# Sums of squares as two rounded matmuls, with remainders made by GpSimd

## The edit

The squares of both halves of the first norm and of the first half of the second norm are rounded to float32r by ScalarE (`sqa_hi`, `sqb_hi`), GpSimd subtracts the rounded value from the square (`sqa_lo`, `sqb_lo`), and TensorE sums both with two float32r matmuls into the same bank instead of one float32 matmul. The second half of the second norm stays as it was. GpSimd does its subtraction at the head of a product's weight work, two products after the square's slot. `ssb` of the first half goes from slot 34 to 36, `ssa` from slots 61 and 63 to 64 and 66, and the reciprocals of the first norm from slots 63 and 70 to 68 and 71.

```diff
@@ -110,17 +110,18 @@
 TR_AT = [(8, 9), (13, 14), (18, 19), (23, 24), (28,), (33,), (37,), (41,)]
 PV_AT = [11, 16, 21, 26, 30, 35, 39, 43]
 DVT_AT = (0, 3)
-SSB_AT = (34, 50)
+SSB_AT = (36, 50)
 CLIPB_AT, SQB_AT, OVERB_AT, ROOTB_AT, FINB_AT = (30, 46), (31, 47), (42, 51), (45, 53), (47, 54)
 GATEB_AT, MULB_AT = (10, 13), (11, 14)
 F_AT = (10, 12)
 F_SCALE_AT = (10, 15)
 LEV_AT = [18, 23, 28, 32, 37, 41, 45, 48]
 PAIR_AT = [s + 1 for s in LEV_AT[1:]]
-VT_AT, KT_AT, ST_AT, O_AT, SSA_AT = (21, 26), (50, 51), (53, 54), (56, 57), (61, 63)
-CLIPA_AT, SQA_AT, OVERA_AT, ROOTA_AT, FINA_AT = (58, 59), (59, 60), (63, 70), (73, 73), (75, 76)
+VT_AT, KT_AT, ST_AT, O_AT, SSA_AT = (21, 26), (50, 51), (53, 54), (56, 57), (64, 66)
+CLIPA_AT, SQA_AT, OVERA_AT, ROOTA_AT, FINA_AT = (58, 59), (59, 60), (68, 71), (73, 73), (75, 76)
 GATEA_AT, MULA_AT = (25, 28), (26, 29)
 GATEA_0, MULA_0 = (30, 33), (31, 34)
+LOW_LEAD = 2
 SUM_HIGH_AT = {16: M6, 20: M5, 24: M7, 28: M4}
 SUM_LOW_AT = {17: M6, 21: M5, 26: M7, 30: M4}
 EVICT_AT = {19: (2, 0), 23: (2, 1), 27: (3, 0), 29: (3, 1)}
@@ -129,6 +130,15 @@
 GATE_SUM_AT = [4 * ROUND_SLOTS + e for e in (12, 13, 23, 24, 27, 30, 33, 38)]
 GATE_AT = 4 * ROUND_SLOTS + 43
 PIECES = [(0, 2), (2, 4), (4, 8)]
+
+
+def squares_low(n):
+
+    out = []
+    for h in range(HEADS):
+        out += [("a", h, e) for e in range(2) if n == (ROUND_SLOTS * h + SQA_AT[e]) // 2 + LOW_LEAD]
+        out += [("b", h, 0)] * (n == (ROUND_SLOTS * (h + 1) + SQB_AT[0]) // 2 + LOW_LEAD)
+    return out
 
 
 def units(m):
@@ -253,6 +263,10 @@
         va_tok = block_at("va_tok", 46)
         p0 = [block_at(f"p0_{n}", 47 + n) for n in range(2)]
         p1 = block_at("p1", 49)
+        sqa_hi = block_at("sqa_hi", 41, 1, F32R)
+        sqa_lo = block_at("sqa_lo", 37, 1, F32R)
+        sqb_hi = block_at("sqb_hi", 49.5, 0.5, F32R)
+        sqb_lo = block_at("sqb_lo", 54, 0.5, F32R)
         at = block_at("at", 50)
         gate_b = block_at("gate_b", 51)
         oa = block_at("oa", 52)
@@ -386,6 +400,8 @@
         s_sqb = sem("s_sqb")
         s_clipa, s_clipb = sem("s_clipa"), sem("s_clipb")
         s_sqa = sem("s_sqa")
+        s_sqah, s_sqal = sem("s_sqah"), sem("s_sqal")
+        s_sqbh, s_sqbl = sem("s_sqbh"), sem("s_sqbl")
         s_rva, s_rvb = sem("s_rva"), sem("s_rvb")
         s_rta, s_rtb = sem("s_rta"), sem("s_rtb")
         s_oah = sem("s_oah")
@@ -694,8 +710,21 @@
                 pool.wait_ge(s_wq[j // 2][2 * (j % 2) + kh], 16)
                 split(v, 0, w_raw[j // 2][2 * (j % 2) + kh])
             first_sum(2)
+            def square_low(kind, h, e):
+
+                if kind == "a":
+                    pool.wait_ge(s_sqah, 2 * h + e + 1)
+                    pool.tensor_tensor(part(sqa_lo, e), part(k, e), part(sqa_hi, e).bitcast(F32),
+                                       ALU.subtract).then_inc(s_sqal, 1)
+                else:
+                    pool.wait_ge(s_sqbh, h + 1)
+                    pool.tensor_tensor(sqb_lo[:, :], sig[:, :], sqb_hi[:, :].bitcast(F32),
+                                       ALU.subtract).then_inc(s_sqbl, 1)
+
             for g in range(2, GROUPS):
                 for m in range(PROD):
+                    for kind, h, e in squares_low(PROD * g + m):
+                        square_low(kind, h, e)
                     weights(g, m)
                 if g + 1 < GROUPS:
                     first_sum(g + 1)
@@ -836,11 +865,19 @@
                         if cc > 0:
                             last = pe.matmul(dst, st[:, (cc - 1) * P:cc * P], q[:, cs], start=False, stop=True)
                 elif name == "ssa":
-                    pe.wait_ge(s_sqa, 2 * h + n + 1)
-                    last = pe.matmul(by[:, :], ones[:, :], k[:, n * HALF:(n + 1) * HALF], start=True, stop=True)
+                    pe.wait_ge(s_sqah, 2 * h + n + 1)
+                    pe.matmul(by[:, :], ones[:, :].bitcast(F32R), part(sqa_hi, n), start=True, stop=False)
+                    pe.wait_ge(s_sqal, 2 * h + n + 1)
+                    last = pe.matmul(by[:, :], ones[:, :].bitcast(F32R), part(sqa_lo, n), start=False, stop=True)
                 elif name == "ssb":
-                    pe.wait_ge(s_sqb, 2 * h + n + 1)
-                    last = pe.matmul(bx[:, :], ones[:, :], (sig, p1)[n][:, 0:HALF], start=True, stop=True)
+                    if n:
+                        pe.wait_ge(s_sqb, 2 * h + 2)
+                        last = pe.matmul(bx[:, :], ones[:, :], p1[:, 0:HALF], start=True, stop=True)
+                    else:
+                        pe.wait_ge(s_sqbh, h + 1)
+                        pe.matmul(bx[:, :], ones[:, :].bitcast(F32R), sqb_hi[:, :], start=True, stop=False)
+                        pe.wait_ge(s_sqbl, h + 1)
+                        last = pe.matmul(bx[:, :], ones[:, :].bitcast(F32R), sqb_lo[:, :], start=False, stop=True)
                 last.then_inc(s_unit[name], 1)
 
 
@@ -1349,6 +1386,9 @@
                 for h, e in recurrence(m, SQA_AT):
                     act.wait_ge(s_clipa, 2 * h + e + 1)
                     act.activation(part(k, e), part(k, e), ACT.Square, scale=DOWN).then_inc(s_sqa, 1)
+                    act.wait_ge(s_sqa, 2 * h + e + 1)
+                    act.wait_ge(s_unit["o"], 2 * h + 2)
+                    act.activation(part(sqa_hi, e), part(k, e), ACT.Copy).then_inc(s_sqah, 1)
                 for h, e in recurrence(m, ROOTA_AT):
                     act.wait_ge(s_rva, 2 * h + e + 1)
                     act.activation(part(rms, e), part(rms, e), ACT.Sqrt).then_inc(s_rta, 1)
@@ -1356,6 +1396,10 @@
                     act.wait_ge(s_clipb, 2 * h + e + 1)
                     t = (sig, p1)[e][:, 0:HALF]
                     act.activation(t, t, ACT.Square, scale=DOWN).then_inc(s_sqb, 1)
+                    if e == 0:
+                        act.wait_ge(s_sqb, 2 * h + 1)
+                        act.wait_ge(s_comb, row_no(h, 4) + 1)
+                        act.activation(sqb_hi[:, :], t, ACT.Copy).then_inc(s_sqbh, 1)
                 if m in SUM_HIGH_AT:
                     e = SUM_HIGH_AT[m]
                     if e == M6:
```

## What the kernel has to compute

```python
def rms_norm(x, gain):
    xf = x.astype(jnp.float32)
    xf = xf * lax.rsqrt(jnp.mean(xf * xf, axis=-1, keepdims=True) + RMS_EPS)
    return (xf * gain.astype(jnp.float32)).astype(x.dtype)
...
        o_a = hgrn2_chunked(hq.reshape(B, S, HG_HEADS, HG_KEY_DIM).astype(f32), k_in,
                            hi.reshape(B, S, HG_HEADS, HG_VAL_DIM).astype(f32), log_f)
        o_a = rms_norm(o_a, hg_norm_gain[l].reshape(HG_HEADS, HG_VAL_DIM))
...
        o_b = diff_attention(dq.reshape(B, S, DIFF_HEADS, 2, DIFF_HEAD_DIM),
                             dk.reshape(B, S, DIFF_HEADS, 2, DIFF_HEAD_DIM),
                             dv.reshape(B, S, DIFF_HEADS, 2 * DIFF_HEAD_DIM), lam)
        o_b = rms_norm(o_b, diff_norm_gain[l].reshape(DIFF_HEADS, 2 * DIFF_HEAD_DIM)) * (1.0 - lam_init)
```

## Where the time went without the edit

| what | value |
|---|---|
| time, median of 3 runs (877.6, 878.0 and 879.42) | 878.0 us |
| span of the profiled execution (its own time is not listed apart) | 876.5 us |
| PE, TensorE matmul: busy | 837.7 us, 96% |
| ACT, ScalarE: busy | 471.5 us, 54% |
| POOL, GpSimd: busy | 476.7 us, 54% |
| DVE, VectorE: busy | 609.5 us, 70% |
| matmuls of `ssa` (L840): 16 records, two for each of the 8 units | 8.6 us |
| GpSimd's idle time ahead of the weights' remainders (L647), up to ScalarE's `w_hi` | 249.1 us |
| mean granted TensorE clock | 0.993 of full speed |

### Profiler output for the unedited kernel

How to read it: one execution, slowest core, us unless ns; L and a number is a source line. 1 busy time by engine, 2 the same in 40 slices (tenths; PEclk the granted TensorE clock), 3 DMA queues, 4 the chain that set the end, 5 groups by cost and what they waited for, 6 DMA issues and landing times. The chain is left out here.

```text
span 876.5 us, 13099 instructions
## 1 busy us (share of the span) xinstructions
PE 837.7 (96%) x4781; PEld 661.6 (75%) x4781; DVE 609.5 (70%) x712; ACT 471.5 (54%) x861; POOL 476.7 (54%) x363
## 2 busy tenths in 40 slices
PE   2799899999999999999999999999999999999997
PEld 2578687777877777876777777778788888887885
DVE  3888863798694897776887857996401265697775
ACT  7677333876345776436855437754454641333452
POOL 6053665455564545563454654666778712236884
PEclk9999999999999999999999999999999999999999
DMA  9912011102110120120121013151211561202222
GB/s 322 353 39 61 1 49 49 49 1 73 49 49 25 49 70 4 49 73 17 32 73 34 17 49 121 51 166 49 73 48 54 208 207 48 85 25 97 97 96 96
DMA packets 75586, 68.11 MB, mean 78 GB/s; under 512 B 3652, under 2 KB 65156, under 8 KB 75524
## 3 DMA queue, kind: packets, MB, share of 16 engines
q1 hardware_dynamic: 75408, 67.25, 23.9%
q10 hardware_dynamic: 116, 0.03, 0.0%
HBM read 58.88 MB, written 8.39 MB: 77 GB/s over the span
## 5 line engine op out<-in xcount | busy, mean ns | idle before, releaser
L647 POOL TENSOR_TENSOR w_lo<-w_raw,w_hi 128x512 fp32r<-128x512 f32 x140 | 189.8, 1357 | 250.1 <-ACT w_hi L1225 249.1
L959 PE MATMUL pj<-b_hi,w_hi 128*128 128x512 f32 x712 | 298.9, 420 | 2.2 <-issue 1.3
L961 PE MATMUL pj<-b_hi,w_lo 128*128 128x512 f32 x712 | 279.6, 393 | 0.0
L960 PE MATMUL pj<-b_lo,w_hi 128*128 128x512 f32 x712 | 278.7, 391 | 0.0
L959 PEld LDWEIGHTS pj<-b_hi,w_hi 128*128 128x128 f32 x712 | 134.2, 189 | 43.7 <-issue 12.5
L961 PEld LDWEIGHTS pj<-b_hi,w_lo 128*128 128x128 f32 x712 | 134.0, 188 | 29.8
L960 PEld LDWEIGHTS pj<-b_lo,w_hi 128*128 128x128 f32 x712 | 134.6, 189 | 25.8 <-issue 3.1
L1225 ACT ACTIVATE w_hi<-w_raw 128x512 fp32r<-128x512 f32 x132 | 82.8, 627 | 54.8 <-PE pj L961 50.4
L628 POOL TENSOR_TENSOR w_raw<-w_raw,w_raw 128x512 f32<-128x512 f32 x66 | 94.6, 1433 | 3.5 <-DMA w_raw<-in_w_in 0.6
L708 POOL TENSOR_TENSOR wb_lo<-wb_raw,wb_hi 128x512 fp32r<-128x512 f32 x16 | 22.7, 1420 | 63.3 <-ACT wb_hi L1295 63.3
L1240 ACT ACTIVATE p<-sp,cols 128x1024 f32<-128x1024 f32 (+7 forms) x64 | 46.9, 738 | 0.8
(11 more groups left out here) (290 smaller groups left out, 1637.6 us busy)
## 6 DMA issues: line engine op xcount, KB each, us to landing
w_raw<-in_w_in SPq DMA_DIRECT2D x96, 256.0 KB, 4.0
x_in<-in_x SPq DMA_DIRECT2D x8, 512.0 KB, 7.6
ada<-in_w_ada SPq DMA_DIRECT2D x16, 256.0 KB, 7.0
ada<-in_w_ada SPq DMA_DIRECT2D x8, 512.0 KB, 7.9
ada_g<-in_w_ada SPq DMA_DIRECT2D x8, 512.0 KB, 3.7
res<-in_x SPq DMA_DIRECT2D x8, 512.0 KB, 4.0
out_x<-rows_o SPq DMA_DIRECT2D x7, 512.0 KB, 2.9
o_kepta<-oa SPq DMA_DIRECT2D x4, 512.0 KB, 6.2
```

What stands on the lines that cost most here:

```text
L647: pool.tensor_tensor(w_lo[slot(v)][:, :], raw[:, :], w_hi[slot(v)][:, :].bitcast(F32), ALU.subtract).then_inc(s_wlo, 1)
L959: pe.matmul(bank[:, :], wh, part(bh, kk), start=(fresh and kk == 0), stop=False, skip_group_check=True)
L960: pe.matmul(bank[:, :], wh, part(bl, kk), start=False, stop=False, skip_group_check=True)
L961: last = pe.matmul(bank[:, :], wl, part(bh, kk), start=False, stop=(kk == 3), skip_group_check=True)
```

## Timing with the edit

The kernel now needs 3.4% more time.

The changed kernel takes 908.42 us (median of four runs, 906.62 to 908.85) against 878.33 us before: a ratio of 1.0338, 95% interval 1.0323 to 1.0352. It is 30.1 us slower, 7.5 us for each of the four heads.

A forecast was written before the change was run, and what follows sets the result against it. The prediction took TensorE to bound the kernel where the change acts. First-norm losses of 9.2 us less 1.6 saved in the second norm gave +7.6, taken as +6.5: 884.5 us, range 877.5 to 889.5.

The forecast's parts named there:

- the sum: Whole kernel: the forecast's total of savings and losses, +7.6 us, of which +6.5 us was taken.
- the chain that was forecast: First norm: GpSimd's subtractions delay its weight work, ScalarE waits for that, TensorE stalls; about 2.3 us per head.
- The sums are cheaper, 12 x 0.40 = 4.8 us: TensorE, both norms: two rounded matmuls cost 0.46 us against 0.86 for an old sum; twelve save 4.8 us.
- the 1.6 us forecast: Second norm: it should have room for the added work and gives 4 x 0.40 = 1.6 us.
- GpSimd's remainder of the first square delays a weight remainder, and TensorE stalls about 1.2 us: First norm: the remainder for product 31 lands near 281.65, TensorE wants it at 280.5 and stalls about 1.2 us.
- The second one holds GpSimd's weight sum, ScalarE waits for it, and the attention transposes wait until 290.6 instead of 288.74: First norm: weight sum near 288.4, ScalarE's attention copy near 290.0 instead of 288.10, transposes until about 290.6.
- Each head loses 2.3 us, in all 9.2: First norm: with both moved sums still to pay, each head loses about 2.3 us, 4 x 2.3 = 9.2 us.
- A stall may swallow waits already there, 1.1 us: TensorE: new stalls may swallow existing waits, so +6.5 us was taken instead of the summed +7.6.

## Looking back

### Why the prediction was wrong

The direction was right; the size was not: +6.5 us was forecast, 889.5 us was the top of the range, and 908.42 was measured. The direction did not hang on luck. With the reciprocals put apart, the cause that the sum left out, the kernel was still about 12.6 us slower than before, by the chain that was forecast: GpSimd's new subtractions delay its weight work, ScalarE waits for that, and TensorE for both.

The main cause of the measured outcome is the new place of the first norm's two reciprocals on VectorE, 3.34 us each, from slots 63 and 70 to slots 68 and 71. Moved alone in the kernel before, they cost 14.2 us; put apart again (slots 65 and 70) in the changed kernel, with the split, the copies and GpSimd's work left as they are, they gave back 18.0 of the 30.1 us. The path: the reciprocals, their multiplications and one gate product occupy VectorE almost without a gap from 311.51 to 322.83 us of the second head, the attention combine queues behind them in program order, and TensorE waits 3.2 us per head (4.2 in the last) for the combine before it can transpose its result, 13.7 us in all against 2.3 before.

The TensorE clock then adds to it: after that wait the granted clock was 0.50 in three of the four heads. From the start of those transposes the same matmuls took 2.7, 1.5 and 2.2 us longer in these heads than in the kernel with the reciprocals apart. With the 11.4 us of added waiting that makes 17.8 us, against the 18.0 measured. Moved alone in the kernel before, the reciprocals cost less: TensorE waited only 1.9 us in the first head, and its clock stayed at 1.00 there.

Point by point:

- *The sums are cheaper, 12 x 0.40 = 4.8 us.* The rate holds: matmuls of the pair start 0.24 us apart, against 0.86 us for a whole float32 sum. As time only four of the twelve could be measured alone: the second norm's split by itself took 877.28 us, a ratio of 0.9991 (0.9982 to 1.0000), which fits the 1.6 us forecast and fits no gain as well.
- *GpSimd's remainder of the first square delays a weight remainder, and TensorE stalls about 1.2 us.* Right: 1.11 us in the second head. With a smaller wait for the next weight remainder (0.50 us) it came to 6.5 us over all.
- *The second one holds GpSimd's weight sum, ScalarE waits for it, and the attention transposes wait until 290.6 instead of 288.74.* Right in kind, short in size: the transposes came 2.8 us late in the second head where 1.9 was reckoned. GpSimd's second subtraction took 2.26 us there, not 1.3.
- *Each head loses 2.3 us, in all 9.2.* This is the step that failed. It added up the waits of the GpSimd and ScalarE chain and charged the moved sums with their own matmul time; it put no price on the reciprocals moved with them, the longest instructions of the norm. That missing term was worth 14.2 us moved alone and 18.0 us in the changed kernel. The chain that was priced came out too small as well: with the reciprocals apart the rest of the change cost about 12.6 us (a ratio of 1.0144 to the kernel before) where the sum said 7.6. In the second head it cost 4.0 us, not 2.3: 2.8 for the transposes, about 0.5 for the sum behind them, and a wait of 0.69 us until ScalarE had evicted that sum, which no term covered. (The 2.3 comes out as 1.9 and one sum of 0.46; the step speaks of both sums, but the first stands ahead of those transposes, in slot 64.) GpSimd's place was worth 10.0 us: with its first-norm remainders moved one and two products later the changed kernel took 898.44 us, and the same edit in the kernel with the reciprocals apart gave 9.7 (890.38 to 880.72).
- *A stall may swallow waits already there, 1.1 us.* About so: the kernel before has four waits of up to 0.4 us for ScalarE's copy of the transposed attention block, 1.4 us in all, and they are not among the waits of the changed kernel. The two causes themselves do not swallow each other: taken out together they gave 27.7 us, and 18.0 and 10.0 one by one.

The clock term fits a sentence of the Trainium skill: "Advanced Engine Details and Errata", section "Clock Domains", says that TensorE's array clock is gated to 1.2 GHz when idle. The trace agrees in three heads, with a granted clock of 0.50 behind waits of 3.17, 3.17 and 4.17 us; in the third head the clock stayed at 1.00 behind a wait of 3.17 us.

### What to carry to other kernels

When a change moves a unit to a later slot, everything that hangs on the unit moves too: look up the longest instruction among them (here 3.34 us of VectorE for a 0.86 us matmul), and read on its own engine what stands behind it in the new place. VectorE was 67% busy over the span of the changed kernel, yet it idled 5.6 us in the place that was given up and not at all ahead of the combine in the place that was taken. In an engine that works in program order, an item put ahead of another's work has to have its input ready there; the same remainders one and two products later took 10 us off.

### What the runs showed of the hardware

- In the changed kernel the granted clock fell to 0.50 behind TensorE's waits of 3.17 us in the first and second heads and of 4.17 us in the fourth, and it stayed at 1.00 behind an equal wait of 3.17 us in the third. In the first head it was still 0.50 in the window from 197 to 198 us, 4.5 us after the matmuls had begun again at 192.50.
- A GpSimd subtraction that otherwise takes 1.3 us took 2.26 us where it started at 292.79, 0.18 us behind VectorE's combine (292.61 to 293.89), which reads two tensors in SBUF. With this remainder moved two products later it took 1.29 to 1.31 us in every head. The Trainium skill, "SBUF — State Buffer", section "SBUF: two separate sides", says that VectorE and GpSimd share a pair of ports: where a VectorE instruction with two SBUF inputs meets a GpSimd instruction that reads SBUF, the one that starts first holds the pair to its end and the other blocks. The trace agrees: 2.26 us is the rest of the combine (1.10 us) and 1.16 us more, a little under the usual length.
